# Low halves of the gated network's weight slabs: a ScalarE negation and an accumulating DMA in place of a GpSimd subtraction

## The chip, the cores and the metric

The kernel runs on one core of one Trainium2 chip. A core has TensorE (PE; its weight loads are listed as PEld), VectorE (DVE), ScalarE (ACT), GpSimd (POOL) and SyncE (SP), each with a queue of its own that it works off in order, and 16 DMA engines. The metric is the device time of one execution in microseconds (us); the median of three runs is given. Times inside an execution come from one profiled execution of the same program.

## The reference

Two layers work on 512 tokens of width 1024 in float32. Each layer adds a mixer, a cross attention to 256 memory tokens, and a gated network to the running state `h`. The change touches the last of these:

```python
def conv_glu_ffn(h_norm, w_in, conv_w, conv_b, w_out):
    gate, up = jnp.split(h_norm @ w_in, 2, axis=-1)       # 1024 -> 2 x 2816
    S = gate.shape[1]
    padded = jnp.pad(gate, ((0, 0), (CONV_WIDTH - 1, 0), (0, 0)))
    conv = conv_b
    for t in range(CONV_WIDTH):                            # 3 taps along the tokens
        conv = conv + padded[:, t:t + S, :] * conv_w[t]
    return (jax.nn.silu(conv) * up) @ w_out                # 2816 -> 1024
```

## The kernel before

Every product is made from three passes on TensorE with operands rounded to fp32r: high half by high half, high by low, low by high (`product`, lines 639, 641, 643). An operand's high half is the rounded value, its low half is the value minus the high half. Weights are cut into slabs of 128 x 1024 (115 a layer, 230 in all; some are smaller). A slab goes through four steps, each on its own engine:

- SP loads it from HBM into one of three buffers `raw` (line 458).
- ACT copies it to one of three buffers `w_hi`, which rounds it (line 1173, in `split_through`). For slab k it waits for the load and until TensorE has finished slab k-3, which used the same buffer.
- POOL writes `w_lo` = `raw` - `w_hi` (line 565), when `w_hi` is there.
- TensorE uses both (`use`, which waits for the low half). SP loads slab k+3 into the same `raw` buffer once the low half of slab k is written.

The gated network is the last part of a layer, with 68 of its 115 slabs. It runs in two groups of 11 chunks of 128 features. A chunk n has a gate slab (here G0, G1, ...) and an up slab (U0, U1, ...), 24 matmuls of 512 columns each; the very first two, G0 and U0, are worked in turns of half a slab. After 11 chunks follow 12 slabs of the output weights (`ffn_out`), ten of 24 matmuls and two of 12 (the sixth of each half). VectorE scales the gate, makes the three-tap convolution (lines 1946 to 1951), scales the up half (1954), multiplies (1956) and writes the low half of the product (1958); ACT applies the silu (1537) and writes the product's high half (1539).

The order on ACT is written by hand. In chunk n it first splits all slabs up to the one two ahead of the gate slab, then all up to two ahead of the up slab, then waits for VectorE's convolution, applies the silu, waits for the product and rounds it. A slab's split therefore stands behind the silu and the rounding of the chunk before. In front of the first chunk stand the norm's roundings and squares (1190, 1193). The order on POOL is the order of the slabs; within the gated network POOL does nothing else.

Of the kernel before, what the change touches and what calls it, by code (L numbers as in the profile page):

```python
# [27 lines left out]
def build_trunk(nc, A, out):  # L28
# [55 lines left out]
    spread_of, at = {}, 0  # L84
# [101 lines left out]
            half_of(("ffo", g), A["w_ffn_out"], FCG, half, k0=g * FCG)  # L186
    NS = len(slabs)
    RAW, SPLIT, SLAB = 3, 3, 1024
    FIRST_K = KD // 2

    with ExitStack() as ctx:
# [33 lines left out]
        def place(name, kb, shape, dt=f32):  # L225
# [79 lines left out]

        pb = [ctx.enter_context(nc.psum_tensor(f"bank{i}", [P, 512], f32)) for i in range(8)]

        names = """lo_split hi_split slab_used spread_in mem_in rows_t gains_ready chain_v chain_a chain_p
            hT_mm h_in h_sq_done h_sq_sum r_cols_mm hk_mm hk_evac x_hi_done x_lo_done r_done r_diag_done r_mm r_bc_done
            lat_mm lat_evac lat_sq_done lat_sq_sum lat_hi_done lat_lo_done lat_ss_mm r_lat_done  # L310
            rope_mm rope_lr_done rope_t rope_evac q_mm q_evac k_mm k_evac v_mm v_evac qk_ss qk_r qk_done qkT_mm qkT_evac
# [6 lines left out]
            nope_in sq_done tab_done kr_done identity_done constants_made bounds_done nope_done pos_in logits_in mix_rows_in rows_in pairs_made logits_shifted logits_exp angles_done tables_done""".split()  # L318
        S = {n: ctx.enter_context(nc.semaphore(n)) for n in names}
        raw_in = [ctx.enter_context(nc.semaphore(f"raw_in{i}")) for i in range(RAW)]  # L320
        x_in = [ctx.enter_context(nc.semaphore(f"x_in{t}")) for t in range(NT)]
        stored = ctx.enter_context(nc.semaphore("stored"))

# [63 lines left out]
        def odd_blocks(a, m):  # L387
# [1 line left out]
            return a.rearrange("p f (b two m) -> p f b two m", two=2, m=m)[:, :, :, 1, :]  # L389

        PER_LAYER = dict(
            lo_split=NS, hi_split=NS, spread_in=16 * (1 + len(spread_of)), mem_in=16 * MT, zeroed=7, pair_prod=1, lat_sq_sum=2, tab_done=8,
            qk_prod=1, scores_base=2 * NT, decays_done=len(BLOCKS), k_level=2 * len(BLOCKS), h_sq_done=3 * KD, h_sq_sum=3, r_cols_mm=2, rope_mm=1, lat_mm=4,
            r_mm=2, feat_mm=len(FEATS), lat_ss_mm=1, rope_t=1, q_mm=2 * NT, k_mm=NT, v_mm=NT, tok_mm=2 * NT, qkT_mm=4 * NT,
            gate_mm=1, diag_mm=2, score_mm=20, probsT_mm=20, pv_mm=2 * NH, sweep_mm=4 * len(LEVELS), khat_t=3, u_mm=NT - 1,
# [15 lines left out]
        with nc.Block() as block:  # L411
# [5 lines left out]
            def _(sp):  # L417
# [17 lines left out]
                for layer in range(DEPTH):  # L435
                    for i, (nk, cols, src) in enumerate(slabs):
                        gi = layer * NS + i
                        if i == slab_at["q_up", 0]:
                            sp.dma_start(w_gate[ROPE:ROPE_LR, :], A["gla_w_gate"][layer]).then_inc(S["spread_in"], 16)
                            for name, (c, n) in spread_of.items():  # L440
                                sp.dma_start(spread[:, c:c + n], A[name][layer].partition_broadcast(P)
                                             ).then_inc(S["spread_in"], 16)
                        if i == slab_at["mix", 1, 0]:
                            sp.wait_ge(S["pv_mm"], past(layer, "pv_mm") + NH)
                            sp.wait_ge(S["gate_done"], past(layer, "gate_done") + 1)
                            sp.wait_ge(S["probsT_mm"], past(layer, "probsT_mm") + MLA_ITEMS)
                            sp.wait_ge(S["sweep_mm"], past(layer, "sweep_mm") + 4 * len(LEVELS))
                            for m in range(MT):
                                sp.dma_start(mem_tok[:, m, :], A["mem"][0, m * P:(m + 1) * P, :]).then_inc(S["mem_in"], 16)
                        if gi >= RAW:  # L450
                            sp.wait_ge(S["lo_split"], gi - RAW + 1)
                        for dst, part in src(layer, raw[gi % RAW]):
                            if gi == 0:
                                sp.dma_start(dst[:, 0:FIRST_K, :], part[:, 0:FIRST_K, :]).then_inc(raw_in[0], 16)
                                x_tile(NT - 1)
                                sp.dma_start(dst[:, FIRST_K:KD, :], part[:, FIRST_K:KD, :]).then_inc(S["first_rest_in"], 16)
                            else:
                                sp.dma_start(dst, part).then_inc(raw_in[gi % RAW], 16)
                            total[gi % RAW] += 16
                        arrivals.append(total[gi % RAW])  # L460
                        if gi == 0:
                            small_rows()
# [65 lines left out]
            def _(pool):  # L528
# [27 lines left out]
                for layer in range(DEPTH):  # L556
                    for i, (nk, cols, _) in enumerate(slabs):
                        gi, n, c0 = layer * NS + i, nk * cols, 0
                        if gi == 0:
                            c0 = FIRST_K * P  # L560
                            pool.wait_ge(S["first_hi"], 1)
                            pool.tensor_tensor(w_lo[0][:, 0:c0], raw[0][:, 0:c0], w_hi[0][:, 0:c0].bitcast(f32), ALU.subtract
                                               ).then_inc(S["first_lo"], 1)
                        pool.wait_ge(S["hi_split"], gi + 1)
                        pool.tensor_tensor(w_lo[gi % SPLIT][:, c0:n], raw[gi % RAW][:, c0:n],  # L565
                                           w_hi[gi % SPLIT][:, c0:n].bitcast(f32), ALU.subtract).then_inc(S["lo_split"], 1)
# [38 lines left out]
            def _(pe):  # L605
# [12 lines left out]
                for layer in range(DEPTH):  # L618
# [11 lines left out]
                    def use(name):  # L630
                        nk, cols, _ = slabs[slab_at[name]]
                        i = layer * NS + slab_at[name]
                        pe.wait_ge(S["lo_split"], i + 1)
                        return [w[i % SPLIT][:, 0:nk * cols].rearrange("p (k c) -> p k c", k=nk) for w in (w_hi, w_lo)]

                    def product(o, a, b, first, last, after=lambda p: None):
# [506 lines left out]
            def _(act_):  # L1143
# [20 lines left out]
                for layer in range(DEPTH):  # L1164
                    def split_through(i):

                        while nsplit[0] <= min(i, DEPTH * NS - 1):
# [2 lines left out]
                            act_.wait_ge(raw_in[k % RAW], arrivals[k])  # L1170
                            if k >= SPLIT:
                                act_.wait_ge(*released[k - SPLIT])
                            act_.activation(w_hi[k % SPLIT][:, 0:n], raw[k % RAW][:, 0:n], ACT.Copy).then_inc(S["hi_split"], 1)  # L1173
                            nsplit[0] += 1

# [816 lines left out]
```

## Time and profile before

| | |
|---|---|
| median of 3 runs | 1417.29 us (1416.8 to 1419.93) |
| span of the profiled execution | 1418.1 us |
| TensorE busy | 1400.8 us, 99% of the span |
| VectorE, ACT, POOL busy | 766.2, 621.9, 666.8 us |
| POOL's line 565, all 230 slabs | 545.9 us |
| ACT's line 1173 | 236.5 us |
| share of the span in the chain that ended last | TensorE 95%, VectorE 2%, the rest 3% |
| gated network | 353 to 715 us (layer 0), 1051 to 1415 us (layer 1) |

The profile's own time is its span, from the first to the last instruction; it lies inside the range of the three runs. A matmul's listed duration (0.39 us) is longer than its distance to the next one, since matmuls are pipelined; the distance between starts is what counts. "Idle before" an instruction is the time its engine stood still in front of it, with the releaser that ended it.

### The profile page before, as it was taken

To read this page: it belongs to the slowest core of one execution; us is meant where nothing else is said; L and a number is where in the kernel's file an instruction comes from. 1 tells how busy PE (TensorE), PEld (TensorE's weight loads), DVE (VectorE), ACT (ScalarE), POOL (GpSimd) and SP (SyncE) were. 2 spreads that over 40 slices of the span, in tenths; PEclk is the share of its full clock that TensorE was granted. 3 is DMA by queue.
4 is the path that set the end of the run, shared out by engine and by line. 5 is a ranking of instruction groups with operands and counts; after the bars stand their busy time and mean duration, and the time that the engine had idled before them with its cause. 6 is when DMAs were issued, how large, how long until landed. Compare 5 with 4: busy or idle time off the path is not lost.

```text
span 1418.1 us, 17472 instructions
## 1 busy us (share of the span) xinstructions
PE 1400.8 (99%) x6863; PEld 1149.9 (81%) x6863; DVE 766.2 (54%) x1120; ACT 621.9 (44%) x1080; POOL 666.8 (47%) x371
## 2 busy tenths in 40 slices
PE   8999999999999999999999999999999999999999
PEld 6888778887788888888888887788778888888887
DVE  5574675565776305663165655836657652066611
ACT  6747482755433212333346555735753322132321
POOL 5635654552444444444346367535344444444443
PEclk9999999999999999999999999999999999999999
DMA  6332002331233323333333220223223333333322
GB/s 181 94 97 72 18 23 88 115 106 58 76 117 90 102 91 104 104 89 97 97 90 102 86 60 15 75 68 112 89 67 97 104 89 97 100 97 97 100 91 87
DMA packets 176305, 125.67 MB, mean 89 GB/s; under 512 B 14657, under 2 KB 152672, under 8 KB 176224
## 3 DMA queue, kind: packets, MB, share of 16 engines
q1 hardware_dynamic: 175664, 124.55, 29.5%
q8 instruction: 55, 0.90, 0.3%
q14 instruction: 26, 0.21, 0.1%
q10 hardware_dynamic: 560, 0.01, 0.0%
HBM read 122.44 MB, written 2.10 MB: 88 GB/s over the span
## 4 chain that ended last, share of the span: by engine, by line
PE 95%; DVE 2%; issue 1%; ACT 1%; DMA 1%; SPq 0%; DVEq 0%
PE bank L639 28%; PE bank L643 28%; PE bank L641 28%; PE bank L813 2%; PE bank L942 1%; PE bank L943 1%; PE bank L801 1%; PE bank L1022 1%; PE bank L982 1%; DVE Q L1831 1%; PE bank L1097 1%; DVE scores_h L1863 1%; PE bank L921 1%; DMA x_tok<-in_x 1%; DVE scores_g L1863 1%
## 5 line engine op out<-in xcount | busy, mean ns | idle before, releaser
L565 POOL TENSOR_TENSOR w_lo<-raw,w_hi 128x1024 fp32r<-128x1024 f32 (+2 forms) x230 | 545.9, 2377 | 664.8 <-ACT w_hi L1173 663.2
L1173 ACT ACTIVATE w_hi<-raw 128x1024 fp32r<-128x1024 f32 (+3 forms) x229 | 236.5, 1035 | 331.0 <-PE bank L643 330.6
L639 PE MATMUL bank<-x_hi,w_hi 128*128 128x512 f32 x944 | 371.4, 393 | 3.3 <-issue 1.6
L643 PE MATMUL bank<-x_hi,w_lo 128*128 128x512 f32 x944 | 367.5, 389 | 0.0
L641 PE MATMUL bank<-x_lo,w_hi 128*128 128x512 f32 x944 | 367.4, 389 | 0.0
L639 PEld LDWEIGHTS bank<-x_hi,w_hi 128*128 128x128 f32 x944 | 177.2, 188 | 46.1 <-issue 6.5
L641 PEld LDWEIGHTS bank<-x_lo,w_hi 128*128 128x128 f32 x944 | 177.2, 188 | 37.4 <-issue 1.4
L643 PEld LDWEIGHTS bank<-x_hi,w_lo 128*128 128x128 f32 x944 | 177.2, 188 | 37.3
L1950 DVE SCALAR_TENSOR_TENSOR conv<-gate_in,gains_all,conv 128x512 f32<-128x512 f32 x44 | 118.1, 2685 | 1.6
L1537 ACT ACTIVATE conv_silu<-conv 128x512 f32<-128x512 f32 x44 | 27.8, 632 | 169.5 <-DVE conv L1951 169.5
L1673 DVE TENSOR_TENSOR h<-h,bank 128x512 f32<-128x512 f32 x48 | 31.8, 681 | 105.2 <-PE bank L643 105.1
L1946 DVE TENSOR_TENSOR gate_in<-bank,r_bc 128x512 f32<-128x512 f32 x44 | 30.4, 691 | 105.9 <-PE bank L643 96.3
L639 PE MATMUL bank<-w_hi,x_hi 128*128 128x512 f32 (+1 forms) x192 | 78.1, 407 | 0.0
L1606 DVE SCALAR_TENSOR_TENSOR x_lo<-h,gains_all,x_hi 128x512 fp32r<-128x512 f32 x40 | 41.8, 1058 | 64.2 <-ACT x_hi L1190 63.1
L643 PE MATMUL bank<-w_hi,x_lo 128*128 128x512 f32 (+1 forms) x192 | 75.2, 391 | 0.0
L641 PE MATMUL bank<-w_lo,x_hi 128*128 128x512 f32 (+1 forms) x192 | 74.9, 390 | 0.0
L639 PE MATMUL bank<-a_hi,w_hi 128*128 128x512 f32 x176 | 68.5, 389 | 0.0
L641 PE MATMUL bank<-a_lo,w_hi 128*128 128x512 f32 x176 | 68.5, 389 | 0.0
L643 PE MATMUL bank<-a_hi,w_lo 128*128 128x512 f32 x176 | 68.5, 389 | 0.0
L639 PE MATMUL bank<-w_hi,a_hi 128*128 128x512 f32 x176 | 68.5, 389 | 0.0
L641 PE MATMUL bank<-w_lo,a_hi 128*128 128x512 f32 x176 | 68.5, 389 | 0.0
L643 PE MATMUL bank<-w_hi,a_lo 128*128 128x512 f32 x176 | 68.5, 389 | 0.0
(318 smaller groups left out, 2276.2 us busy)
## 6 DMA issues: line engine op xcount, KB each, us to landing
raw<-in_w_ffn_in SPq DMA_DIRECT2D x88, 512.0 KB, 3.8
raw<-in_w_ffn_out SPq DMA_DIRECT2D x40, 512.0 KB, 3.6
raw<-in_w_in SPq DMA_DIRECT2D x27, 512.0 KB, 3.8
raw<-in_w_mix_out SPq DMA_DIRECT2D x16, 512.0 KB, 3.9
raw<-in_w_ca_kv SPq DMA_DIRECT2D x32, 256.0 KB, 3.2
raw<-in_w_ca_q SPq DMA_DIRECT2D x8, 512.0 KB, 3.4
raw<-in_w_ca_out SPq DMA_DIRECT2D x8, 512.0 KB, 3.8
raw<-in_w_in SPq DMA_DIRECT2D x12, 256.0 KB, 2.9
```

The source lines that it names most:

```text
L565: pool.tensor_tensor(w_lo[gi % SPLIT][:, c0:n], raw[gi % RAW][:, c0:n], w_hi[gi % SPLIT][:, c0:n].bitcast(f32), ALU.subtract).then_inc(S[" ...
L639: pe.matmul(o, ah, bh, start=first, stop=False)
L641: pe.matmul(o, ah, bl, start=False, stop=False)
L643: mm = pe.matmul(o, al, bh, start=False, stop=last)
L813: mm = pe.matmul(pb[b][:, q0:SEQ], values(n, hd), pT[hd % len(pT)][:, n, q0:SEQ], start=(n == 0), stop=(n == n_blocks - 1))
L1173: act_.activation(w_hi[k % SPLIT][:, 0:n], raw[k % RAW][:, 0:n], ACT.Copy).then_inc(S["hi_split"], 1)
L1537: act_.activation(conv_silu[n % 2][:, :], conv[n % 2][:, :], ACT.Silu).then_inc(S["silu_done"], 1)
L1606: dve.scalar_tensor_tensor(x_lo[:, k, :], h[:, k, :], gain_of(layer + w // 3, name, k), x_hi[:, k, :].bitcast(f32), ALU.mult, ALU.subtract ...
L1673: dve.tensor_tensor(h[:, k, :], h[:, k, :], pb[PROJ_BANKS[base // H_ADDS][half][c]][:, :], ALU.add).then_inc(S["h_added"], 1)
L1863: dve.copy_predicated(odd_blocks(pair, m), mask, bank).then_inc(S["swept"], 1)
L1946: dve.tensor_tensor(gi[:, CONV - 1:], pb[4 * g + 2 * (n % 2)][:, :], r_bc[:, :], ALU.mult).then_inc(S["gate_ready"], 1)
L1950: link(dve.scalar_tensor_tensor(cv[:, :], gi[:, t:t + SEQ], w_(t), cv[:, :], ALU.mult, ALU.add))
```

## The change

For the slabs of the gated network (68 a layer, 136 in all) the low half is made another way. ACT, when it splits slab k, first writes -`w_hi` into `w_lo` (an activation Copy with scale -1 into the rounded type), raises `negated`, then writes `w_hi` as before. POOL waits for `negated` and issues a DMA on its own queue that reads `raw`, reads `w_lo`, and writes the sum back to `w_lo`; its landing raises `lo_in` of that buffer by 16. The other 94 slabs keep the subtraction on POOL. TensorE waits for `lo_in` and `hi_split` where it waited for `lo_split`, and so does SP before it loads a slab into a `raw` buffer that a slab of the gated network used.

```diff
+    FIRST_DMA_LOW = slab_at["gate", 0, 0]
+    pool_lows, dma_lows = {}, {}
+    for gi in range(DEPTH * NS):
+        if gi % NS >= FIRST_DMA_LOW:
+            dma_lows[gi] = 16 * (sum(j % SPLIT == gi % SPLIT for j in dma_lows) + 1)
+        else:
+            pool_lows[gi] = len(pool_lows) + 1
...
+        lo_in = [ctx.enter_context(nc.semaphore(f"lo_in{i}")) for i in range(SPLIT)]
+        def low_ready(gi):
+            return (lo_in[gi % SPLIT], dma_lows[gi]) if gi in dma_lows else (S["lo_split"], pool_lows[gi])
...
                         if gi >= RAW:
-                            sp.wait_ge(S["lo_split"], gi - RAW + 1)
+                            sp.wait_ge(*low_ready(gi - RAW))
+                            if gi - RAW in dma_lows:
+                                sp.wait_ge(S["hi_split"], gi - RAW + 1)
...
+                        if gi in dma_lows:
+                            pool.wait_ge(S["negated"], sum(j <= gi for j in dma_lows))
+                            pool.dma_start(w_lo[gi % SPLIT][:, 0:n], raw[gi % RAW][:, 0:n], accum_op=ALU.add).then_inc(lo_in[gi % SPLIT], 16)
+                            continue
                         pool.wait_ge(S["hi_split"], gi + 1)
...
-                        pe.wait_ge(S["lo_split"], i + 1)
+                        pe.wait_ge(*low_ready(i))
+                        if i in dma_lows:
+                            pe.wait_ge(S["hi_split"], i + 1)
...
+                            if k in dma_lows:
+                                act_.activation(w_lo[k % SPLIT][:, 0:n], raw[k % RAW][:, 0:n], ACT.Copy, scale=-1.0).then_inc(S["negated"], 1)
                             act_.activation(w_hi[k % SPLIT][:, 0:n], raw[k % RAW][:, 0:n], ACT.Copy).then_inc(S["hi_split"], 1)
```

ACT's queue at the start of layer 0's gated network, before (the splits of G0, U0, G1, U1, G2 and U2 with the norm's steps between them):

```order
L1173 ACTIVATE w_hi<-raw 128x1024 [waits proj_mm,raw_in2]
L1190 ACTIVATE x_hi<-h,gains_all 128x512 [waits h_added] x4
L1193 ACTIVATE h_sq<-h 128x512 x4
L1173 ACTIVATE w_hi<-raw 128x1024 [waits slab_used,raw_in0]
L1190 ACTIVATE x_hi<-h,gains_all 128x512 [waits h_added] x4
L1193 ACTIVATE h_sq<-h 128x512 x4
L1173 ACTIVATE w_hi<-raw 128x1024 [waits proj_mm,raw_in1]
L1173 ACTIVATE w_hi<-raw 128x1024 [waits ffn_mm,raw_in2]
L1173 ACTIVATE w_hi<-raw 128x1024 [waits ffn_mm,raw_in0]
L1181 ACTIVATE r_bc<-bank,eps_c 128x512 [waits r_mm]
L1182 ACTIVATE r_bc<-r_bc 128x512 [waits chain_a]
L1173 ACTIVATE w_hi<-raw 128x1024 [waits ffn_mm,raw_in1]
```

The same place after, from the first norm step on:

```order
L1215 ACTIVATE x_hi<-h,gains_all 128x512 [waits h_added] x4
L1218 ACTIVATE h_sq<-h 128x512 x4
L1197 ACTIVATE w_lo<-raw 128x1024 [waits slab_used,raw_in0]
L1198 ACTIVATE w_hi<-raw 128x1024
L1215 ACTIVATE x_hi<-h,gains_all 128x512 [waits h_added] x4
L1218 ACTIVATE h_sq<-h 128x512 x4
L1197 ACTIVATE w_lo<-raw 128x1024 [waits proj_mm,raw_in1]
L1198 ACTIVATE w_hi<-raw 128x1024
L1197 ACTIVATE w_lo<-raw 128x1024 [waits ffn_mm,raw_in2]
L1198 ACTIVATE w_hi<-raw 128x1024
```

In front of each split stands one more activation, which now carries the waits.

POOL's queue from the last steps of the mixer's recurrence through layer 0's gated network, before:

```order
L524 TENSOR_TENSOR sg_tok<-sg_tok,spread 128x512 x3
L565 TENSOR_TENSOR w_lo<-raw,w_hi 128x1024 [waits hi_split] x49
L565 TENSOR_TENSOR w_lo<-raw,w_hi 128x512 [waits hi_split]
L565 TENSOR_TENSOR w_lo<-raw,w_hi 128x1024 [waits hi_split] x5
L565 TENSOR_TENSOR w_lo<-raw,w_hi 128x512 [waits hi_split]
```

And after:

```order
L541 TENSOR_TENSOR sg_tok<-sg_tok,spread 128x512 x3
L586 TENSOR_TENSOR w_lo<-raw,w_hi 128x1024 [waits hi_split] x22
L583 DMA w_lo<-raw 128x1024 [waits negated] x27
L583 DMA w_lo<-raw 128x512 [waits negated]
L583 DMA w_lo<-raw 128x1024 [waits negated] x5
L583 DMA w_lo<-raw 128x512 [waits negated]
```

The subtractions stop with the slabs of cross attention; the gated network's slabs are DMAs that wait for the negation alone, not for `w_hi`.

## Rows read from the trace of the kernel before

**Rows 1.** The page: busy time by engine, and the granted clock in 40 slices.

```profile
PE 1400.8 (99%) x6863; PEld 1149.9 (81%) x6863; DVE 766.2 (54%) x1120; ACT 621.9 (44%) x1080; POOL 666.8 (47%) x371
...
PEclk9999999999999999999999999999999999999999
```

**Rows 2.** Stretches of layer 0's network: PE, PEld, DVE, ACT, POOL busy, clock, DMA, GB/s.

```profile
372.00:540.00 168.00, 166.84 (x737) 137.82 (x736) 83.03 (x85) 47.09 (x56) 75.06 (x32) 1.00 0.32 96
540.00:715.00 175.00, 175.00 (x774) 144.91 (x773) 84.78 (x89) 54.06 (x66) 75.99 (x33) 1.00 0.33 96
```

**Rows 3.** Timeline: start, duration, engine, line, tiles, [idle before]; ACT in mid network, layer 1.

```profile
1155.79 1.04 ACT L1173 ACTIVATE w_hi<-raw 128x1024 fp32r<-128x1024 f32 x1
...
1166.67 1.04 ACT L1173 ACTIVATE w_hi<-raw 128x1024 fp32r<-128x1024 f32 x1
...
1197.38 1.06 ACT L1173 ACTIVATE w_hi<-raw 128x1024 fp32r<-128x1024 f32 x1 [4.81 <-PE bank L643]
```

**Rows 4.** Timeline, TensorE: first matmuls of a gate slab and of an output slab, layer 1.

```profile
1164.48 0.39 PE L639 MATMUL bank<-x_hi,w_hi 128*128 128x512 f32 x1
1164.71 0.39 PE L641 MATMUL bank<-x_lo,w_hi 128*128 128x512 f32 x1
...
1205.28 0.39 PE L639 MATMUL bank<-w_hi,a_hi 128*128 128x512 f32 x1
```

**Rows 5.** The page's group of POOL's subtractions: busy, mean ns, idle before, releaser.

```profile
L565 POOL TENSOR_TENSOR w_lo<-raw,w_hi 128x1024 fp32r<-128x1024 f32 (+2 forms) x230 | 545.9, 2377 | 664.8 <-ACT w_hi L1173 663.2
```

**Rows 6.** Timeline, ACT and TensorE: splits and first uses of G1 and G3, layer 0.

```profile
360.00 1.05 ACT L1173 ACTIVATE w_hi<-raw 128x1024 fp32r<-128x1024 f32 x1
364.39 0.39 PE L639 MATMUL bank<-x_hi,w_hi 128*128 128x512 f32 x1
...
372.15 1.04 ACT L1173 ACTIVATE w_hi<-raw 128x1024 fp32r<-128x1024 f32 x1
373.21 1.28 ACT L1537 ACT_TABLE_LOAD   x1
377.18 0.63 ACT L1537 ACTIVATE conv_silu<-conv 128x512 f32<-128x512 f32 x1 [2.69 <-DVE conv L1951]
384.79 1.99 ACT L1173 ACTIVATE w_hi<-raw 128x1024 fp32r<-128x1024 f32 x2
388.38 0.47 PE L639 MATMUL bank<-x_hi,w_hi 128*128 128x512 f32 x1 [1.16 <-issue]
```

**Rows 7.** Timeline, ACT and TensorE: the same two slabs in layer 1.

```profile
1057.70 1.05 ACT L1173 ACTIVATE w_hi<-raw 128x1024 fp32r<-128x1024 f32 x1
1062.09 0.39 PE L639 MATMUL bank<-x_hi,w_hi 128*128 128x512 f32 x1
...
1082.48 1.99 ACT L1173 ACTIVATE w_hi<-raw 128x1024 fp32r<-128x1024 f32 x2
1086.52 0.39 PE L639 MATMUL bank<-x_hi,w_hi 128*128 128x512 f32 x1
```

**Rows 8.** Timeline, POOL and VectorE: subtractions for G3 and U3; two convolution taps, layer 0.

```profile
373.27 2.54 POOL L565 TENSOR_TENSOR w_lo<-raw,w_hi 128x1024 fp32r<-128x1024 f32 x1 [3.51 <-ACT w_hi L1173]
385.91 4.90 POOL L565 TENSOR_TENSOR w_lo<-raw,w_hi 128x1024 fp32r<-128x1024 f32 x2 [10.10 <-ACT w_hi L1173]
...
373.59 2.77 DVE L1950 SCALAR_TENSOR_TENSOR conv<-gate_in,gains_all,conv 128x512 f32<-128x512 f32 x1
376.39 0.75 DVE L1951 SCALAR_TENSOR_TENSOR conv<-gate_in,gains_all,conv 128x512 f32<-128x512 f32 x1
```

**Rows 9.** DMA issues by line: count, size, median us from issue to landing.

```profile
raw<-in_w_ffn_in SPq DMA_DIRECT2D x88, 512.0 KB, 3.8
raw<-in_w_ffn_out SPq DMA_DIRECT2D x40, 512.0 KB, 3.6
...
raw<-in_w_q_up SPq DMA_DIRECT2D x8, 128.0 KB, 2.4
raw<-in_w_q_up SPq DMA_DIRECT2D x8, 64.0 KB, 2.5
```

More of the change, by code:

```diff
@@ L306, in build_trunk @@
         pb = [ctx.enter_context(nc.psum_tensor(f"bank{i}", [P, 512], f32)) for i in range(8)]
-        names = """lo_split hi_split slab_used spread_in mem_in rows_t gains_ready chain_v chain_a chain_p
+        names = """lo_split hi_split negated slab_used spread_in mem_in rows_t gains_ready chain_v chain_a chain_p
             hT_mm h_in h_sq_done h_sq_sum r_cols_mm hk_mm hk_evac x_hi_done x_lo_done r_done r_diag_done r_mm r_bc_done
@@ L391, in build_trunk @@
         PER_LAYER = dict(
-            lo_split=NS, hi_split=NS, spread_in=16 * (1 + len(spread_of)), mem_in=16 * MT, zeroed=7, pair_prod=1, lat_sq_sum=2, tab_done=8,
+            spread_in=16 * (1 + len(spread_of)), mem_in=16 * MT, zeroed=7, pair_prod=1, lat_sq_sum=2, tab_done=8,
             qk_prod=1, scores_base=2 * NT, decays_done=len(BLOCKS), k_level=2 * len(BLOCKS), h_sq_done=3 * KD, h_sq_sum=3, r_cols_mm=2, rope_mm=1, lat_mm=4,
```

## Prediction

> **What bounds the kernel now.** I read the page first, then the stretches of the gated network, then the timeline around single slabs. The page shows TensorE busy for 99% of the span at full granted clock, and POOL and ACT below half [rows 1]. In the stretch from 540 to 715 us TensorE has no idle time at all; from 372 to 540 us it misses 168.00 - 166.84 = 1.16 us [rows 2]. Matmuls start 0.227 us apart (0.23 between the two rows of G-slab starts), so a slab of 24 takes 5.44 us; ACT's split comes back after 1166.67 - 1155.79 = 10.88 us, which is one chunk, or two slabs [rows 3, 4]. The network is paced by TensorE alone, and the change takes no matmul away. POOL's 545.9 us of subtractions [rows 5] lie beside TensorE's work; taking 136 of the 230 away frees an engine that nobody waits for. So there is next to nothing to win: the one idle spell in the network, 1.16 us before G3 in layer 0 [rows 6], is the whole of it. The question is whether the new way to the low half still arrives in time.
>
> **What is removed and added on the way of one slab.** Before: split 1.05 us, then a subtraction of 2.4 us (2377 ns mean) [rows 3, 5], so 3.5 us from the start of ACT's split to the finished low half. After: negation, priced as the copy of the same shape, 1.05 us; then a DMA, of unknown time X, which I count from the end of the negation to TensorE's first matmul. The copy to `w_hi` runs beside the DMA and ends 1.05 us after the negation, so it isn't last as long as X is over 1.05.
>
> **How much time a slab has.** From the start of the split to the first matmul, less the negation:
> - A gate slab in mid network: 1164.48 - 1155.79 - 1.05 = 7.64 us [rows 3, 4]. There are about 40 of these. Up slabs and most output slabs have more, since their split doesn't stand behind the silu.
> - An output slab with the short slab ahead of it: 1205.28 - 1197.38 - 1.05 = 6.85 us [rows 3, 4]. There are 12, in six pairs.
> - G1, whose split stands behind the norm's squares: 364.39 - 360.00 - 1.05 = 3.34 us in layer 0, and 1062.09 - 1057.70 - 1.05 = 3.34 us in layer 1 [rows 6, 7].
> - G3, whose split stands behind the silu of chunk 1: 388.38 - 384.79 - 1.05 = 2.54 us, and 1086.52 - 1082.48 - 1.05 = 2.99 us [rows 6, 7]. Here the change gives something back. VectorE's second tap took 2.77 us while POOL subtracted (373.27 to 375.81) and the third, with POOL idle, took 0.75 [rows 8]. Without the subtraction the convolution of chunk 0 ends 2.0 us sooner. ACT, though, has U2's split first, now twice 1.05 from 372.15 on, and then the table load of 1.28 us, so the silu of chunk 0 starts at about 375.6 and not at 377.18: 1.58 us sooner [rows 6]. The chain to G3's split moves with it: 2.54 + 1.58 = 4.1 us and 2.99 + 1.58 = 4.6 us.
>
> What ACT's extra 1.05 us a slab delays otherwise is covered: ACT is busy 47.09 of 168 us in that stretch [rows 2] and, in mid network, waits for TensorE to release the slab (4.81 us idle before the output slab's split) [rows 3]. U0 is late in the same way as G1 but the delay is not added, because G1's own lateness, counted on the same clock, is the larger one. TensorE's second wait per slab stands on a matmul that already waits for several semaphores and costs nothing while both are met.
>
> **The queues.** On POOL nothing but further DMAs of the network stands behind a wait for `negated`, and after the last of a layer come subtractions for which nobody is in a hurry. SP waits for the landing before it loads slab k+3. With X = 5.5 a mid-network low half is there at 1155.79 + 1.05 + 5.5 = 1162.3; the load takes 3.8 us [rows 9] and ACT wants the buffer again three slabs later, at 1155.79 + 16.3 = 1172.1, so 6 us are spare.
>
> **The price X.** The trace has no DMA from GpSimd's queue, none from SBUF to SBUF, and none that adds. Bounds come from the loads [rows 9]. A load of 64 or 128 KB lands after 2.4 to 2.5 us, one of 512 KB after 3.6 to 3.8: 2.4 us that don't depend on size (an estimate from these rows) and 1.3 for 512 KB. Below: as cheap as the small loads, 2.4. Next: as a plain load, 3.6 to 3.8. If the two reads are what counts, 2.4 + 2 x 1.3 = 5.0. Above: if adding halves the rate again, 2.4 + 4 x 1.3 = 7.6. Descriptors that GpSimd writes itself come on top, with no row; I put 0.5 us for that, a choice and not a reading. I take X = 5.0 + 0.5 = 5.5, nearest to the two-read case, since the DMA must read two tiles and write one.
>
> The Trainium skill, "DMA: Bandwidth & Descriptors", section "Anatomy of one DMA", gives about 2.0 us plus bytes over 436,000 per us for a DMA from this queue, 3.2 us for 512 KB; by that all four slabs would be in time and the sum would be nothing. No row here shows such a DMA. "Collectives: The Full Stack" of the same skill, section "The bandwidth ceiling: the fold count and why AG ≠ RS ≠ AR", says that a reduction reads two sources per write and runs at half the rate of a copy; with both pages X would be about 4.4 us and the sum about 2 us.
>
> **The sum.** TensorE waits X - 3.34 twice, X - 4.1 once and X - 4.6 once: 4X - 15.4. Each wait shifts everything after it, and TensorE has no idle time later to take it back. With 5.5: 2.16 + 2.16 + 1.4 + 0.9 = 6.6 us. The profiled span was 1418.1 us, so 1424.7 us in a profile; the median of the three runs is 0.8 us under it, 1417.29, so 1423.9.
>
> **Rivals.**
> - *In time after all (not slower).* The place is G1 and G3; the price is 4X - 15.4, so up to X = 4.55 it stays under 2.8 us, 0.2%, about what a measurement of this kernel can tell from no change. At a plain load's 3.6 us it is 2 x 0.26 = 0.5 us: about 1417.8. For it: a load of the same size lands in 3.6 to 3.8 us, from HBM and in small pieces [rows 9]. Against: one more read, an addition, and a queue whose descriptors an engine writes. This is where the first page named above points.
> - *The DMA becomes the bound.* Loads take a 0.32 to 0.33 share of the DMA engines [rows 2], 1.8 us of a slab's 5.44. That leaves 3.6 us for the addition, just twice a load. If it takes longer, every slab waits: at 4.6 us, 136 x 1.0 = 136 us, about 1553. Short of that, a long X: at X = 9 the early slabs cost 20.6 us, the six pairs 6 x 2.15 = 13, and the mid gate slabs 1.36 at every second one (a wait gives the next one slack), 19 x 1.36 = 26; with 60 us in all, 1477. For it: moving two streams lies at the edge already. Against: loads come in small pieces (512 bytes a row), this DMA in rows of 4 KB.
> - *Faster.* Only the 1.16 us before G3 can vanish [rows 6], 0.1%. An X of 2.4 does it: 1416.1, which counts as no change.
>
> **How the numbers follow.** Forecast, X from 4.55 to about 7: 0.55; time from 1420 to 1431 (4 x 7 - 15.4 = 12.6, and 0.9 for the six pairs). In time: 0.20, from 1416 to 1420. DMA far later or the bound: 0.22, from 1431 up without a clear end. Faster by something that the trace doesn't show: 0.03. So slower 0.77, same 0.20, faster 0.03. The range takes in all of the first two and the start of the third, up to X = 8.5: 1416.5 to 1465.
>
> **What would show it.** Right: new idle time of TensorE before G1 and G3 in both layers, ended by the landing of `w_lo`, some 2 us and 1 us long, and none in mid network; VectorE's line 1950 at 0.75 us in all 44 cases; X between 4.6 and 7. In time: no such idle time, and the gap at 387 us gone. Bound by DMA: a DMA share near 1 in the network, and TensorE idle at every slab. What would make the whole wrong: matmuls further apart than 0.227 us, or a lower granted clock, neither of which the sum has a term for.

## The result, and the profile after

The changed kernel takes 1421.16 us, median of 12 runs (1419.29 to 1423.26), beside 1417.26 us for the kernel before in 12 runs (1415.72 to 1419.93): ratio 1.0028, 95% interval [1.0019, 1.0036], 3.9 us slower. The profiled execution took 1420.78 us, with a span of 1419.0. The profiled execution of before took 1419.93 us (span 1418.1), the slowest of its 12, so the two spans can't be subtracted; what follows compares the two traces place by place.

The page of the changed kernel: busy times, the DMA engines' busy tenths in 40 slices, DMA queues (packets, MB, share of 16 engines), the group of the additions, three kinds of DMA issue.

```profile
PE 1398.9 (99%) x6863; PEld 1146.8 (81%) x6863; DVE 654.2 (46%) x1120; ACT 747.7 (53%) x1216; POOL 463.1 (33%) x371
...
DMA  6332012333798888898833210223248887899986
...
q1 hardware_dynamic: 175664, 124.55, 29.2%
q0 software_dynamic: 19584, 69.21, 28.0%
...
L583 POOL DMA_DIRECT2D w_lo<-raw x136 | 118.0, 868 | 612.2 <-ACT w_lo L1197 612.2
...
w_lo<-raw POOLq DMA_DIRECT2D x128, 512.0 KB, 5.4
raw<-in_w_ffn_in SPq DMA_DIRECT2D x88, 512.0 KB, 4.9
raw<-in_w_ffn_out SPq DMA_DIRECT2D x40, 512.0 KB, 4.1
```

Against [rows 1], POOL lost 204 us of work, VectorE 112, and ACT gained 126, and none of it moved TensorE, which does the same 6863 matmuls. The new DMAs (q0) take 28.0% of the DMA engines, nearly as much as all loads of the kernel together (q1, 29.2%). In the network the loads slowed from 3.8 to 4.9 us and from 3.6 to 4.1 [rows 9].

The stretches of [rows 2], after (busy us and count of PE, PEld, DVE, ACT, POOL; granted clock; DMA share; GB/s):

```profile
372.00:540.00 168.00, 166.13 (x734) 137.24 (x733) 56.70 (x84) 74.78 (x87) 27.44 (x32) 1.00 0.87 191
540.00:715.00 175.00, 175.00 (x774) 144.91 (x773) 62.30 (x89) 82.72 (x97) 31.75 (x33) 1.00 0.86 190
```

The DMA share went from 0.32 and 0.33 to 0.87 and 0.86, and still TensorE stands for nothing from 540 to 715. From 372 to 540 it misses 1.87 us instead of 1.16, all of it at one place, G3. The timeline (start, duration, engine, line, tiles, [idle before]) of the places where TensorE stands or only just doesn't: U0, G1 and G3 of layer 0, and in layer 1 slab 35 of the network (counted from G0 = 0), the second one behind a short slab.

```profile
348.29 1.04 ACT L1197 ACTIVATE w_lo<-raw 128x1024 fp32r<-128x1024 f32 x1
349.64 0.87 POOL L583 DMA_DIRECT2D w_lo<-raw  x1 [6.96 <-ACT w_lo L1197]
354.24 0.47 PE L662 MATMUL bank<-x_hi,w_hi 128*128 128x512 f32 x1 [0.46 <-DVE h L1698]
...
356.52 1.05 ACT L1197 ACTIVATE w_lo<-raw 128x1024 fp32r<-128x1024 f32 x1
357.86 0.85 POOL L583 DMA_DIRECT2D w_lo<-raw  x1 [7.35 <-ACT w_lo L1197]
362.49 0.45 PE L662 MATMUL bank<-x_hi,w_hi 128*128 128x512 f32 x1
...
373.63 0.63 ACT L1562 ACTIVATE conv_silu<-conv 128x512 f32<-128x512 f32 x1
381.23 1.05 ACT L1197 ACTIVATE w_lo<-raw 128x1024 fp32r<-128x1024 f32 x1
382.63 0.85 POOL L583 DMA_DIRECT2D w_lo<-raw  x1 [10.06 <-ACT w_lo L1197]
387.25 0.47 PE L662 MATMUL bank<-x_hi,w_hi 128*128 128x512 f32 x1 [1.86 <-issue]
...
1233.18 1.06 ACT L1197 ACTIVATE w_lo<-raw 128x1024 fp32r<-128x1024 f32 x1 [3.43 <-PE bank L666]
1234.60 0.86 POOL L583 DMA_DIRECT2D w_lo<-raw  x1 [4.47 <-ACT w_lo L1197]
1241.48 0.47 PE L662 MATMUL bank<-x_hi,w_hi 128*128 128x512 f32 x1 [0.24 <-issue]
```

One addition, read step by step at G3: the negation ends at 382.28, GpSimd begins to issue 0.35 us later, and TensorE's first matmul follows 4.62 us after that. At U0 the releaser named is VectorE, but its work ended at 353.78; the landing, worked out from the trace's semaphore events, came at 354.15. The landings of G1 and G3 came 0.11 and 0.09 us ahead of their first matmuls, and slab 35's at 1241.39. So the price X, from the end of the negation to the landing, was 4.8 to 4.9 us at U0, G1 and G3, where no other transfer is in the way, and 7.15 us at slab 35. Over all 136 slabs its median is 5.7 us and its maximum 8.4.

Both kernels run the same 6863 matmuls in the same order, so they can be paired one by one. The table gives start times in us; the offset is the start after less the start before, and where it grows, the changed kernel lost time.

| first matmul of | before | after | offset |
|---|---|---|---|
| (last ahead of the network, layer 0) | | | -2.26 |
| G0 | 353.37 | 350.90 | -2.47 |
| U0 | 356.23 | 354.24 | -1.99 |
| G1 | 364.39 | 362.49 | -1.90 |
| G3 | 388.38 | 387.25 | -1.13 |
| (end of the network, layer 0) | | | -1.11 |
| (last ahead of the network, layer 1) | | | -0.36 |
| G0 | 1051.07 | 1050.49 | -0.58 |
| U0 | 1053.93 | 1053.92 | -0.01 |
| G1 | 1062.09 | 1062.18 | +0.09 |
| G3 | 1086.52 | 1086.90 | +0.38 |
| slab 35 | 1240.64 | 1241.48 | +0.84 |
| (end of the network, layer 1) | | | +0.96 |

The two networks lost 1.15 and 1.32 us, 2.5 together, at U0, G3 and slab 35. Between them, for dozens of slabs, the offset stands still. The -2.26 ahead of the first network has nothing to do with the change: it arises between 138 and 197 us, where each of the two executions has stretches at half the granted clock, at places of its own (before: 0.57 on average from 138 to 146 us and from 193 to 197; after: 1.00 in both stretches).

### The profile page after: what moved, and what is told of

Its sections match the earlier page's. It is cut to its first block, busy times and chain, and to the rows that moved or that the text cites. A ratio compares the mean times of both kernels' runs of the same rounds, so it can differ in the third digit from the quotient of the medians.

```text
span 1419.0 us, 17837 instructions
## 1 busy us (share of the span) xinstructions
PE 1398.9 (99%) x6863; PEld 1146.8 (81%) x6863; DVE 654.2 (46%) x1120; ACT 747.7 (53%) x1216; POOL 463.1 (33%) x371
## 3 DMA queue, kind: packets, MB, share of 16 engines
q1 hardware_dynamic: 175664, 124.55, 29.2%
## 4 chain that ended last, share of the span: by engine, by line
PE 95%; DVE 3%; ACT 1%; issue 1%; DMA 0%; SPq 0%; DVEq 0%; ACTq 0%
PE bank L662 27%; PE bank L666 27%; PE bank L664 27%; PE bank L836 2%; PE bank L965 1%; PE bank L966 1%; PE bank L1045 1%; PE bank L824 1%; PE bank L1005 1%; DVE Q L1856 1%; PE bank L1120 1%; PE bank L944 1%; DVE scores_h L1888 1%; DVE scores_g L1888 1%; PE bank L902 0%
## 5 line engine op out<-in xcount | busy, mean ns | idle before, releaser
L583 POOL DMA_DIRECT2D w_lo<-raw x136 | 118.0, 868 | 612.2 <-ACT w_lo L1197 612.2
L586 POOL TENSOR_TENSOR w_lo<-raw,w_hi 128x1024 fp32r<-128x1024 f32 (+3 forms) x94 | 224.6, 2393 | 260.4 <-ACT w_hi L1198 258.9
L1197 ACT ACTIVATE w_lo<-raw 128x1024 fp32r<-128x1024 f32 (+1 forms) x136 | 140.1, 1030 | 203.3 <-PE bank L666 203.2
L1564 ACT ACTIVATE a_hi<-act 128x512 fp32r<-128x512 f32 x44 | 27.8, 633 | 133.5 <-DVE act L1981 133.5
L1979 DVE TENSOR_TENSOR up_s<-bank,r_bc 128x512 f32<-128x512 f32 x44 | 30.4, 691 | 102.1 <-PE bank L666 102.1
```

Source lines behind the costliest of these rows:

```text
L583: pool.dma_start(w_lo[gi % SPLIT][:, 0:n], raw[gi % RAW][:, 0:n], accum_op=ALU.add).then_inc(lo_in[gi % SPLIT], 16)
L1197: act_.activation(w_lo[k % SPLIT][:, 0:n], raw[k % RAW][:, 0:n], ACT.Copy, scale=-1.0).then_inc(S["negated"], 1)
L1979: link(dve.tensor_tensor(up_s[n % 2][:, :], pb[4 * g + 2 * (n % 2) + 1][:, :], r_bc[:, :], ALU.mult))
```

## The experiments

The theory after this reading: single slabs whose low half comes late are all that the change costs. The rivals: ACT's added activation costs by itself; the doubled traffic slows everything; or some slowness that the profile doesn't show. In the diffs, lines of the changed kernel stand with a minus.

### The addition on GpSimd instead of in the DMA

ACT still negates first; GpSimd adds the two tiles as a tensor operation.

```diff
-  dma_lows[gi] = 16 * (sum(j % SPLIT == gi % SPLIT for j in dma_lows) + 1)
+  dma_lows[gi] = 1 * (sum(j % SPLIT == gi % SPLIT for j in dma_lows) + 1)
...
-  pool.dma_start(w_lo[gi % SPLIT][:, 0:n], raw[gi % RAW][:, 0:n], accum_op=ALU.add).then_inc(lo_in[gi % SPLIT], 16)
+  pool.tensor_tensor(w_lo[gi % SPLIT][:, 0:n], raw[gi % RAW][:, 0:n], w_lo[gi % SPLIT][:, 0:n].bitcast(f32), ALU.add).then_inc(lo_in[gi % SPLIT], 1)
```

> As the changed kernel, with ACT's negation, but POOL adds the raw slab in a tensor operation where the DMA was. The low half is ready 1.05 + 2.4 us after ACT begins, as in the kernel before, while ACT has the extra work and VectorE again has POOL beside it. Theory: nothing is late at U0 and at the thin places; before G3 ACT comes about 1 us later than in the kernel before (the extra activation for U2 stands ahead of the silu, and the convolution is slow again), so TensorE waits 1 us more there in layer 0 and 0.5 in layer 1: about 1418.8 us, and line 1950's second tap takes 2.8 us again. Rival (ACT's extra activations are the loss, whoever adds): 1421.

Measured: 1417.79 us beside 1417.05, ratio 1.0004 [0.9995, 1.0013]. The idle time ahead of G3 is that of before (1.16 us in [rows 6]):

```profile
386.47 0.47 PE L662 MATMUL bank<-x_hi,w_hi 128*128 128x512 f32 x1 [1.17 <-POOL w_lo L583]
```

The offset to before is -1.92 at both ends of layer 0's network and -1.05 at both ends of layer 1's. So 136 more activations on ACT cost nothing, not even at G3, where I expected 1 us and 0.5; the loss comes with the DMA.

### The negation made short

ACT negates 8 of the 1024 columns and leaves the others out. The DMA is untouched.

```diff
-  act_.activation(w_lo[k % SPLIT][:, 0:n], raw[k % RAW][:, 0:n], ACT.Copy, scale=-1.0).then_inc(S["negated"], 1)
+  act_.activation(w_lo[k % SPLIT][:, 0:8], raw[k % RAW][:, 0:8], ACT.Copy, scale=-1.0).then_inc(S["negated"], 1)
```

> As the changed kernel, but ACT negates only the first 8 columns of a slab, so the low halves are wrong; the DMA and all waits stay. ACT's extra work per slab falls from 1.05 us to about 0.2 us and each DMA starts about 0.85 us sooner. Theory (lateness of the landing): the waits at U0 (0.7 us in each layer), at G3 (0.7 us more than before in layer 0, 0.4 in layer 1) and at the thin place (0.5) shrink to nothing or nearly: 1417 to 1418 us, ratio 1.000. Rival (busy DMA engines or the queue itself cost the time, not the lateness): stays at 1420 to 1421, ratio above 1.002.

Measured: 1415.44 us beside 1417.23, ratio 0.9985 [0.9976, 0.9994]. The page's group of the negations, and its DMA issues:

```profile
L1197 ACT ACTIVATE w_lo<-raw 128x8 fp32r<-128x8 f32 x136 | 27.6, 203 | 270.7 <-PE bank L666 270.7
...
w_lo<-raw POOLq DMA_DIRECT2D x128, 512.0 KB, 5.5
```

Each DMA starts 0.8 us sooner and takes as long as ever. The waits at U0 are gone, G3's falls to 0.73 us, and the networks' offsets change by -0.75 and +0.11. With the same traffic (a DMA share of 0.87 from 372 to 540 us, as in the changed kernel) and the loss gone, lateness is the cause and traffic is not. The time is 1.6 us under the expectation. Of the 1.8 us won on before, the profile shows 0.6 in the networks; the rest stays open.

### The other way round: `w_hi` first

```diff
+  act_.activation(w_hi[k % SPLIT][:, 0:n], raw[k % RAW][:, 0:n], ACT.Copy).then_inc(S["hi_split"], 1)
   if k in dma_lows:
       act_.activation(w_lo[k % SPLIT][:, 0:n], raw[k % RAW][:, 0:n], ACT.Copy, scale=-1.0).then_inc(S["negated"], 1)
-  act_.activation(w_hi[k % SPLIT][:, 0:n], raw[k % RAW][:, 0:n], ACT.Copy).then_inc(S["hi_split"], 1)
```

> As the changed kernel, but ACT writes the high half before the negated copy, so every DMA starts about 1.0 us later with the same work on every engine. Theory: every place where TensorE waits for the landing waits 1.0 us longer: U0 and G3 in both layers 4 x 1.0, the thin places 1.0 at the first up slab and 0.6 at the slab two behind the first short slab of layer 1, and about as much in layer 0: 1421.2 + 6 = about 1427 us, ratio to before 1.007. Rival (cost of the queue or of the DMA engines' load): no change against the changed kernel, 1421, ratio 1.0028.

Measured: 1429.23 us beside 1417.23, ratio 1.0086 [1.0073, 1.0099], 12.0 us slower. TensorE in layer 0:

```profile
355.15 0.47 PE L662 MATMUL bank<-x_hi,w_hi 128*128 128x512 f32 x1 [1.41 <-issue]
370.27 0.47 PE L662 MATMUL bank<-x_hi,w_hi 128*128 128x512 f32 x1 [0.31 <-issue]
389.13 0.47 PE L662 MATMUL bank<-x_hi,w_hi 128*128 128x512 f32 x1 [2.27 <-issue]
```

One activation (1.05 us) later, U0 is late by 1.57 us instead of 0.62, G3's wait has grown, and places that were just in time now wait: slab 10 by 0.91, thin ones near 511 and 690 us by 1.14 and 0.84. The networks lose 6.4 and 5.2 us. The direction was expected, the size was 2 us more: more slabs stood within 1 us of being late than I had counted.

### A plain copy in place of the addition

The DMA writes `raw` over `w_lo` and leaves the addition out.

```diff
-  pool.dma_start(w_lo[gi % SPLIT][:, 0:n], raw[gi % RAW][:, 0:n], accum_op=ALU.add).then_inc(lo_in[gi % SPLIT], 16)
+  pool.dma_start(w_lo[gi % SPLIT][:, 0:n], raw[gi % RAW][:, 0:n]).then_inc(lo_in[gi % SPLIT], 16)
```

> As the changed kernel, but the DMA copies the raw slab over the negated one and does not add, so the low halves are wrong; it reads one tile per write where the adding DMA reads two. If two reads set the price (the step 2.4 + 2 x 1.3 + 0.5 = 5.5 of the prediction): from the negation's end to the landing, undisturbed, 4.85 - 1.2 = about 3.6 us, the DMA share in the network falls from 0.88 to about 0.6, the waits at U0 and G3 go, and the time is about 1416.5 to 1417.5, as in the run with the short negation. Rival (the price is GpSimd's issue and the fixed part): the landing stays within 0.3 us of 4.85 and the time at 1420 to 1421.

Measured: 1415.51 us beside 1417.05, ratio 0.9986 [0.9977, 0.9995]. From its page:

```profile
DMA  6332012332566566665534220223246565656554
...
q0 software_dynamic: 19584, 69.21, 14.2%
...
L583 POOL DMA_DIRECT2D w_lo<-raw x136 | 72.2, 531 | 653.1 <-ACT w_lo L1197 653.1
...
w_lo<-raw POOLq DMA_DIRECT2D x128, 512.0 KB, 3.4
```

Without the addition the transfer lands after 3.4 us instead of 5.4, takes half the share of the DMA engines (14.2% for 28.0%) and 0.53 us of GpSimd's time instead of 0.87. The 2.0 us are the price of the second read and the addition, GpSimd's longer issue included. At U0, G1 and G3 of layer 0, undisturbed, X falls to 3.2 us; 3.6 was expected. With that the waits go too (offsets -1.35 and -0.35 over the networks), the gap ahead of G3 in layer 0 closes to 0.15 us, and the time is 1.0 us under its expectation.

### The first eight slabs left to GpSimd

```diff
-  FIRST_DMA_LOW = slab_at["gate", 0, 0]
+  FIRST_DMA_LOW = slab_at["gate", 0, 4]
```

> The first eight slabs of each gated network (G0 to U3) keep the subtraction on POOL; the other 120 keep the negation and the accumulating DMA. Theory (TensorE's waits for the landing at U0, G3 and one thin-slab place are the loss): the waits at U0 and the longer one at G3 are gone, the idle time before G3 in layer 0 is about 1.2 us as before the change, only 0.5 us at the first up slab of layer 1's second group stays; time 1417.3 + 0.5 = about 1417.8 us, ratio to before 1.0003. Rival (a part of the 3.9 us, 1.4 us that the aligned profiles do not show as waits for a landing, comes with the use of the DMA queue or with the busier DMA engines): 1417.3 + 0.5 + 1.4 = about 1419.2, ratio 1.0013.

Measured: 1418.80 us beside 1417.23, ratio 1.0014 [1.0004, 1.0023], between the two expectations. U0 no longer waits, and G3 waits the 1.16 us of the kernel before and no more, but the first slab that is now a DMA behind a silu, G4, is late:

```profile
397.19 0.47 PE L662 MATMUL bank<-x_hi,w_hi 128*128 128x512 f32 x1 [0.81 <-issue]
```

There the offset grows by 0.97, and by about 0.5 more at thin places near 505 to 535 us. In layer 1 the 0.5 us that both expectations had at the second group's first up slab came at an output slab near 1209 us instead. The loss had moved to the next place in line: while GpSimd subtracts, VectorE's second tap is slowed again (2.76 us at 385.46, 0.75 at 393.08), and so the chain to G4's negation has less room.

### Only the late slabs left to GpSimd

Slabs 1, 2, 6, 28, 29, 34, 35, 62 and 63 of each network (U0, G1, G3, and the two slabs behind each of three short ones) are subtracted as before, the other 59 go by DMA.

```diff
-  if gi % NS >= FIRST_DMA_LOW:
+  if gi % NS >= FIRST_DMA_LOW and (gi % NS - FIRST_DMA_LOW) not in (1, 2, 6, 28, 29, 34, 35, 62, 63):
```

> Only the slabs whose landing comes late go back to the subtraction on POOL: U0, G1, G3 and the six slabs behind a short output slab, in each layer; the other 118 stay with negation and DMA. Theory: no wait for a landing is left; VectorE's convolution of chunk 0 runs undisturbed, ACT reaches G3's split 1.1 us sooner, so the 1.16 us idle time before G3 in layer 0 shrinks to 0.1 to 0.3 us: 1417.3 - 1.0 = about 1416.3 us, ratio 0.9993. Rival (1.4 us tied to the queue or the DMA engines' load): about 1417.7, ratio 1.0003.

Measured: 1416.29 us beside 1417.23, ratio 0.9990 [0.9981, 0.9998]: with 18 of the 136 DMAs taken back the loss is gone, and the kernel is a trace faster than before. In layer 0 the old gap ahead of G3 is closed, but U3 behind it now waits, since its DMA stands behind G3's subtraction on GpSimd:

```profile
382.04 2.40 POOL L586 TENSOR_TENSOR w_lo<-raw,w_hi 128x1024 fp32r<-128x1024 f32 x1 [9.73 <-ACT w_hi L1198]
384.39 0.87 POOL L583 DMA_DIRECT2D w_lo<-raw  x1
...
391.56 0.47 PE L662 MATMUL bank<-x_hi,w_hi 128*128 128x512 f32 x1 [1.07 <-issue]
```

So U3 (slab 7) was added to the list.

> As e5_late_slabs_on_pool (1416.29 us), with U3 (the network's slab 7) also left to GpSimd's subtraction. In e5 the accumulating DMA for U3 stood on GpSimd behind the subtraction for G3 (issued at 384.39 us) and TensorE stood about 1.2 us before U3 in layer 0. Theory (lateness of single slabs is all that there is): the wait at U3 becomes 0 to 0.9 us, since two subtractions of 2.4 us end at about 386.9 us, and the time falls by 0.3 to 1.2 us, to 1415.1 to 1416.0 us. Rival (two subtractions in a row slow VectorE's third tap and so move the silu and the wait elsewhere, as in the kernel before): no gain, 1416.3 to 1417.3 us.

Measured: 1415.83 us beside 1416.95, ratio 0.9988 [0.9979, 0.9997], within the theory's expectation, though not to be told from the kernel without slab 7. U3's wait went, and one of 0.41 us came at the next slab, G4:

```profile
393.97 0.47 PE L662 MATMUL bank<-x_hi,w_hi 128*128 128x512 f32 x1 [0.41 <-issue]
```

In layer 1 a gate slab in mid network, slab 38, was late too, with 0.56 us of idle time.

### Two halves

Negation and DMA in two column halves each, so that the first half is under way while the second is negated.

```diff
-  dma_lows[gi] = 16 * (sum(j % SPLIT == gi % SPLIT for j in dma_lows) + 1)
+  dma_lows[gi] = 32 * (sum(j % SPLIT == gi % SPLIT for j in dma_lows) + 1)
...
-  pool.wait_ge(S["negated"], sum(j <= gi for j in dma_lows))
-  pool.dma_start(w_lo[gi % SPLIT][:, 0:n], raw[gi % RAW][:, 0:n], accum_op=ALU.add).then_inc(lo_in[gi % SPLIT], 16)
+  for z in range(2):
+      c = slice(z * n // 2, (z + 1) * n // 2)
+      pool.wait_ge(S["negated"], 2 * sum(j < gi for j in dma_lows) + z + 1)
+      pool.dma_start(w_lo[gi % SPLIT][:, c], raw[gi % RAW][:, c], accum_op=ALU.add).then_inc(lo_in[gi % SPLIT], 16)
...
-  act_.activation(w_lo[k % SPLIT][:, 0:n], raw[k % RAW][:, 0:n], ACT.Copy, scale=-1.0).then_inc(S["negated"], 1)
+  for z in range(2):
+      c = slice(z * n // 2, (z + 1) * n // 2)
+      act_.activation(w_lo[k % SPLIT][:, c], raw[k % RAW][:, c], ACT.Copy, scale=-1.0).then_inc(S["negated"], 1)
```

> As the changed kernel, with each slab's negation and DMA cut into two column halves: ACT negates the first half, GpSimd issues its DMA while ACT negates the second, then issues that. GpSimd's issue of 0.86 us is paid twice, beside other work. Theory (lateness of the landing is the loss): the second half's DMA is that of a short slab, 3.65 to 3.9 us from its negation's end, against 4.85; with two activations of 0.63 us for one of 1.05 the landing comes 0.8 to 1.0 us sooner, so the waits at U0 and G3 nearly go: 1417 to 1418.5 us. Rival (the DMA engines' or GpSimd's load): no better than the changed kernel, 1421.

Measured: 1441.65 us beside 1417.05, ratio 1.0167 [1.0154, 1.0180]. The expectation was missed by 23 us. The table of waits (total us, times, longest), then GpSimd's timeline:

```profile
POOL w_lo L585 <- issue: 317.6, 131, 4.7
```

```profile
361.44 0.85 POOL L585 DMA_DIRECT2D w_lo<-raw  x1 [1.67 <-ACT w_lo L1201]
363.24 1.79 POOL L585 DMA_DIRECT2D w_lo<-raw  x2 [0.95 <-issue]
368.77 0.86 POOL L585 DMA_DIRECT2D w_lo<-raw  x1 [3.75 <-issue]
```

GpSimd stood 131 times ahead of a DMA without waiting for another engine, and its second half was issued late. The suspect was the memory that the program sets aside for the descriptors of GpSimd's DMAs (the lists of what to move). The same kernel with twice that:

```diff
-  nc = bacc.Bacc("TRN2", target_bir_lowering=False, num_devices=1, dynamic_dma_scratch_size=1024)
+  nc = bacc.Bacc("TRN2", target_bir_lowering=False, num_devices=1, dynamic_dma_scratch_size=2048)
```

> As e6_two_halves (negation and accumulating DMA in two column halves each), with the memory that GpSimd's DMA descriptors are written to doubled from 1024 to 2048 bytes a partition. Theory (in e6 GpSimd's third DMA in flight stood still because the descriptor memory was full; e6 took 1441.65 us, with GpSimd standing 317.6 us before its DMAs without waiting for another engine): with twice the room the standing falls to under 60 us, the low halves are in time again and the time comes to 1417 to 1420 us. Rival (the sheer number of DMAs or of their small pieces holds GpSimd or the DMA engines up, whatever the room): standing of about 300 us again and 1438 to 1445 us.

Measured: 1423.31 us beside 1417.58, ratio 1.0034 [1.0021, 1.0047]. The waits, and the page's DMA issues:

```profile
POOL w_lo L585 <- ACT w_lo L1201: 493.8, 136, 9.3
...
w_lo<-raw POOLq DMA_DIRECT2D x256, 256.0 KB, 4.8
```

The 317.6 us of standing are gone, so the room for descriptors was the cause of 18.9 of the 24.6 us. The time missed its expectation (1417 to 1420): halves don't pay. A half still takes 4.8 us to land (a whole 5.4), and two issues one after the other take GpSimd 1.75 us instead of 0.87; that these two are the reason was not tested on its own.

### The changed kernel once more

> The changed kernel once more, unaltered. The waits for the landing that the aligned profiles show add up to 2.5 us in the two networks, while the timed difference is 3.9 us (2.7 to 5.1). Theory (the waits are the loss, the rest is scatter of half-clock spells in the attention stages): a time of 1419.5 to 1421, and a profile whose two networks are again 2.3 to 2.7 us longer than before. Rival (something outside the networks costs 1.4 us every time): again 1421 or more, and a stretch outside the networks that is longer than before in this profile as in the first.

Measured: 1421.35 us beside 1417.05, ratio 1.0033 [1.0020, 1.0045]. Both numbers of the theory were missed: the time is over its 1421, and the networks lost 4.6 us, not 2.3 to 2.7. U0 waits 0.61 and 0.66 us, G3 0.70 and 0.25, the same as in the first profile, a thin output slab near 1389 us 0.45, and slab 38 of layer 1, a gate slab in mid network, 0.22. In this profile, the networks lost 2.7 and 1.8 us, most of the excess because behind the wait at G3 the clock fell:

```profile
389.56 0.47 PE L662 MATMUL bank<-x_hi,w_hi 128*128 128x512 f32 x1 [1.86 <-issue]
...
391.48 0.63 PE L664 MATMUL bank<-x_lo,w_hi 128*128 128x512 f32 x1
391.90 0.63 PE L666 MATMUL bank<-x_hi,w_lo 128*128 128x512 f32 x1
```

```profile
390.00:398.00 8.00, 8.00 (x30) 6.46 (x29) 1.61 (x3) 2.75 (x4) 0.86 (x1) 0.79 1.06 218
```

Matmuls start 0.42 us apart instead of 0.227 for about eight matmuls, and from 390 to 398 us the granted clock is 0.79 (in the first profile 1.00 in the same place); that costs 1.6 us.

The rival's steady loss outside the networks isn't seen: between the two networks these two profiles lose 0.75 and 0.23 us against before, but the short negation, `w_hi` first and the late slabs, with nearly the same DMAs, gain 0.65 to 0.85 there.

### All runs together

| us | shift over both networks, profile | timed, less before |
|---|---|---|
| changed, first profile | +2.5 | +3.9 |
| changed, once more | +4.6 | +4.3 |
| addition on GpSimd | 0.0 | +0.7 |
| short negation | -0.6 | -1.8 |
| `w_hi` first | +11.6 | +12.0 |
| plain copy | -1.7 | -1.5 |
| first eight on GpSimd | +2.1 | +1.6 |
| late slabs on GpSimd | -0.5 | -0.9 |
| and U3 | -0.5 | -1.1 |
| two halves | +22.6 | +24.6 |
| two halves, more room | +3.7 | +5.7 |

The timed difference follows the shift that one profile shows over the networks, give or take 2 us.

## Why the prediction was right, and where it was off

The forecast was 6.6 us slower; 3.9 were measured, by the mechanism that was forecast (TensorE waits for single low halves), but not at the places of the sum.

**Bound and gain: right.** TensorE paces the network. Where GpSimd is relieved and no low half is late (plain copy), the networks end 1.7 us sooner: 1.0 of the 1.16 us that I had listed at G3, and 0.35 at the start of each network, which I had not.

**The step after the silu: right.** I had VectorE's second tap fall to 0.75 us and the silu of chunk 0 start 1.58 us sooner. The tap's line, after:

```profile
L1975 DVE SCALAR_TENSOR_TENSOR conv<-gate_in,gains_all,conv x44: 750/750/754, 371.8 to 1351.9; 128x512 f32<-128x512 f32 x44
```

All 44 take 0.75 us (minimum, median, maximum). Counted from G1's first matmul the silu starts at 373.63 - 362.49 = 11.14 us, before at 377.18 - 364.39 = 12.79 [rows 6]: 1.65 sooner. With the measured X of 4.9 the terms X - 4.1 and X - 4.6 give 0.8 and 0.3; G3 was late by 0.77 and 0.29. The tap's line before, for comparison, at a median of 2.84 us:

```profile
L1950 DVE SCALAR_TENSOR_TENSOR conv<-gate_in,gains_all,conv x44: 751/2839/2840, 373.6 to 1351.0; 128x512 f32<-128x512 f32 x44
```

**The price X: mis-sized.** I took 5.0 for two reads and put 0.5 on top for the descriptors. At the places of the sum X was 4.8 to 4.9; the two-read estimate, worked out from loads of three sizes [rows 9], was the better one, and it already held what GpSimd does. Only its total hit, though: the plain copy's X was 3.2 us where the estimate's parts make 2.4 + 1.3 = 3.7, and the second read and the addition cost 1.7 us, not 1.3. With 4.85 the same formula gives 4 x 4.85 - 15.4 = 4.0 us. That this is the timed 3.9 is partly luck: the formula counts 3.0 us up to G1 where the profile has 0.8, it has no term for slab 35 (0.5), and 1.4 us of the timed loss are in no wait of the first profile.

**The term for G1: wrong.** That is also the sign that failed: no idle time stands ahead of G1 in either layer. I counted 2.16 us at G1 in each layer and left U0 out because "G1's own lateness … is the larger one". The trace has it the other way: TensorE waits at U0, by 0.62 and 0.70 us, and G1 adds 0.09 and 0.10. Net of 0.35 us won just ahead of U0, the two layers lost 0.36 and 0.45 up to G1, where 1.51 was due in each even with the measured X. The reason is the relief that I had given to the convolution and not to the norm. Two of VectorE's `x_lo` instructions there, before, with GpSimd subtracting beside them:

```profile
344.25 2.38 DVE L1606 SCALAR_TENSOR_TENSOR x_lo<-h,gains_all,x_hi 128x512 fp32r<-128x512 f32 x1 [2.44 <-ACT x_hi L1190]
354.11 1.28 DVE L1606 SCALAR_TENSOR_TENSOR x_lo<-h,gains_all,x_hi 128x512 fp32r<-128x512 f32 x1 [0.20 <-ACT x_hi L1190]
```

The same two after:

```profile
342.93 0.75 DVE L1631 SCALAR_TENSOR_TENSOR x_lo<-h,gains_all,x_hi 128x512 fp32r<-128x512 f32 x1 [3.39 <-ACT x_hi L1215]
351.17 0.75 DVE L1631 SCALAR_TENSOR_TENSOR x_lo<-h,gains_all,x_hi 128x512 fp32r<-128x512 f32 x1 [0.20 <-ACT x_hi L1215]
```

ACT's norm steps wait for VectorE's `h` additions, which stand behind these, so ACT reached G1's slab sooner: 360.00 - 2.26 = 357.74 would be its split in step with TensorE's offset, 356.52 is its negation. That is 1.2 us more slack, 4.56 instead of 3.34, and X - 4.56, plus the 0.11 us from landing to matmul, is the 0.36 measured. The run with the addition on GpSimd bears it out: there the two `x_lo` took 1.44 and 1.28 us, and G1's negation began at 358.09, in step with that run's offset (360.00 - 1.92 = 358.08).

**Mid network: nearly right.** In the first profile no mid-network gate slab waits, at a DMA share of 0.87. In each of the two profiles one slab behind a short one came late (slab 35 by 0.52 us, an output slab by 0.45). That slack was put at 6.85 us; at slab 35 it was 1241.08 - 1234.24 = 6.84 (1241.08 is its first matmul before, 1240.64, with the offset of 0.44 just ahead of it), and X reached 7.15 there, with loads on their way beside the addition. In the second profile X reached 7.8 at slab 38, and that gate slab, whose slack was put at 7.64, waited 0.22. The forecast let X go "to about 7", but as one X for all slabs; 4.8 at the early slabs and over 7 at some later ones was not in it. (By its own terms the range's end of 1465 belongs to an X of 8.6, not 8.5; nothing hangs on that.)

**The rival of the DMA as the bound** was wrong but not far off: a share of 0.87. The additions took 28.0% of 1419 us for 136 slabs, 2.9 us each, where 3.6 us were free.

The Trainium skill, "DMA: Bandwidth & Descriptors", section "Anatomy of one DMA", led to 3.2 us for 512 KB on this queue. The plain copy's 3.4 us in the network is near it; the accumulating DMA's 5.4 us is not. The skill's "Collectives: The Full Stack", section "The bandwidth ceiling: the fold count and why AG ≠ RS ≠ AR", which says of a reduction between cores that it reads two sources for each write and runs at half a copy's rate, gave an estimate of 4.4 us for X together with the first page, where 4.8 to 4.9 were measured; the doubled share (28.0% for 14.2%) agrees with it, and of the two pages it was the one to follow.

**What stays open.** The first profile shows 2.5 us of loss in the networks, the second 4.6, the runs 3.9 and 4.3. The stretch of half clock behind G3's wait (1.6 us) would close most of that gap if it came often. Five profiles have a wait of 1.86 us or more there, and two of them show the stretch: the changed kernel's second, and the two halves' (0.72 from 388 to 394 us). The changed kernel's first, `w_hi` first and the two halves with more room stay at 1.00. At that rate it would cost some 0.6 us on average (an estimate, 1.6 x 2/5), so part of the gap has no cause yet.

## What to carry to other kernels

Taking work from an idle engine saves next to nothing; what counts is how long the replacement takes from its first step to its last, at the few places where the slack is thinnest. Find these places ahead of time by listing, slab by slab, when the data is there and when it is wanted, and count a relief (here VectorE freed from GpSimd's company) at every step of the chain, not only at the one looked at. Where the new way is slower but cheap, use it for the slabs that have time and keep the old way for the others.

## What the runs showed of the hardware

- An accumulating DMA of 512 KB from SBUF to SBUF costs the DMA engines twice what a plain copy does (28.0% of their time for 14.2%), GpSimd 0.87 us instead of 0.53, and 5.4 us to landing instead of 3.4.
- With DMAs of half the size, GpSimd stood 317.6 us ahead of its issues until the memory for its descriptors was doubled; then it stood there for nothing.
- DMA traffic in SBUF, at a share of 0.87, doesn't slow VectorE's three-operand instruction (0.75 us in all 44 cases), while with GpSimd's subtractions beside it its median was 2.84 us.
- TensorE stood for 1.86 us ahead of G3 in both profiles of the changed kernel; in one of them its granted clock fell to the lower of its two levels (1.2 GHz) soon after it resumed (0.79 on average from 390 to 398 us), and in the other it stayed at 1.00.
- Loads from HBM beside the additions landed after 4.9 us instead of 3.8 (512 KB, median).
